# The tail of a one-core decoder layer: h kept in PSUM for the last three scatters, the last down-projection in a bank of its own, and the final norm worked bank by bank

**Trace summary.** One profiled execution on the slowest core, in us unless ns is written; L12 is line 12 of the kernel. 1 busy time (PEld: TensorE's weight loads), 2 busy tenths in 40 slices (PEclk: granted clock), 3 DMA queues, 4 the chain that ended last, 5 costly groups with the idle time before them and its releaser, 6 DMA issues.

```text
span 1268.2 us, 17143 instructions
## 1 busy us (share of the span) xinstructions
PE 1157.0 (91%) x7193; PEld 594.8 (47%) x7193; DVE 452.5 (36%) x771; ACT 242.6 (19%) x339; POOL 11.9 (1%) x31
## 2 busy tenths in 40 slices
PE   8999999999999999888888888888888888888885
PEld 7998987888633343333333333333333333333322
DVE  5663547666532232222222222332222222222324
ACT  5444545554301010100000000000010000000001
POOL 2000000000000000000000000000000000000000
PEclk9999999999999999999999999999999999999998
DMA  9455333367799999999999999999999999999994
GB/s 289 169 198 189 128 135 140 139 265 285 315 429 427 426 429 428 429 428 428 428 428 428 429 428 428 429 427 429 428 429 427 429 427 429 429 429 428 426 427 168
DMA packets 57085, 456.91 MB, mean 360 GB/s; under 512 B 6397, under 2 KB 8585, under 8 KB 32442
## 3 DMA queue, kind: packets, MB, share of 16 engines
q1 hardware_dynamic: 56472, 454.30, 86.5%
q10 hardware_dynamic: 578, 2.10, 0.4%
HBM read 455.34 MB, written 1.05 MB: 360 GB/s over the span
## 4 chain that ended last, share of the span: by engine, by line
PE 48%; DMA 47%; DVE 2%; ACT 1%; issue 1%; SPq 0%; ACTq 0%; DVEq 0%
PE ps L1230 47%; DMA ring<-in_w_up_dram 36%; DMA arena<-in_w_up_dram 11%; DMA arena<-in_ln_w_dram 0%; PE ps L1374 0%; PE ps L1638 0%; ACT w_split L506 0%; PE ps L1249 0%; PE ps L1576 0%; DVE h_sb L1145 0%; DVE w_split L760 0%; DVE h_sb L1224 0%; DVE arena L919 0%; PE ps L1480 0%; PE ps L1340 0%
## 5 line engine op out<-in xcount | busy, mean ns | idle before, releaser
L1230 PE MATMUL ps<-ring,arena 128*64 128x512 f32 x2304 | 515.2, 595 | 66.7 <-DMA ring<-in_w_up_dram 66.7
L1230 PEld LDWEIGHTS ps<-ring,arena 128*64 128x64 f32 x2304 | 158.2, 137 | 394.3 <-issue 265.0
L1230 PE MATMUL ps<-arena 128*64 128x512 f32 (+3 forms) x932 | 203.9, 551 | 24.2 <-DMA arena<-in_w_up_dram 21.9
L1153 DVE TENSOR_SCALAR arena<-ps 128x512 f32<-128x512 f32 x32 | 22.1, 692 | 500.7 <-PE ps L1230 500.7
L760 DVE TENSOR_TENSOR w_split<-ring,w_split 128x2048 fp32r<-128x2048 f32 x48 | 109.8, 2291 | 110.2 <-ACT w_split L506 110.1
L1230 PEld LDWEIGHTS ps<-arena 128*64 128x64 f32 (+2 forms) x932 | 77.3, 146 | 136.9 <-issue 90.1
L697 ACT ACTIVATE arena<-arena 128x512 f32<-128x512 f32 x32 | 20.2, 631 | 563.7 <-DVE arena L1153 563.7
L1230 PE MATMUL ps<-w_split,x_split 128*128 128x512 f32 x528 | 123.4, 392 | 0.5 <-ACT arena L538 0.5
L1230 PEld LDWEIGHTS ps<-w_split,x_split 128*128 128x128 f32 x528 | 98.5, 188 | 21.2 <-issue 1.2
L506 ACT ACTIVATE w_split<-ring 128x2048 fp32r<-128x2048 f32 x48 | 91.6, 1910 | 64.5 <-PE ps L1230 58.5
L1230 PE MATMUL ps<-x_split,w_split 128*128 128x256 f32 x768 | 94.2, 284 | 0.0
(11 more groups left out here) (223 smaller groups left out, 597.9 us busy)
## 6 DMA issues: line engine op xcount, KB each, us to landing
ring<-in_w_up_dram SPq DMA_DIRECT2D x96, 2048.0 KB, 34.8
ring<-in_w_down_dram SPq DMA_DIRECT2D x47, 2048.0 KB, 35.3
arena<-in_w_up_dram SPq DMA_DIRECT2D x32, 2048.0 KB, 34.8
ring<-in_w_in_dram SPq DMA_DIRECT2D x18, 2048.0 KB, 7.8
arena<-in_w_down_dram SPq DMA_DIRECT2D x16, 2048.0 KB, 35.3
ring<-in_w_proj_b_dram SPq DMA_DIRECT2D x2, 2048.0 KB, 7.8
ring<-in_w_out_dram SPq DMA_DIRECT2D x2, 2048.0 KB, 12.6
ring<-in_w_in_dram SPq DMA_DIRECT2D x2, 1024.0 KB, 8.8
```

What stands on the lines that cost most here:

```text
L1153: dve.tensor_scalar(glu_c, ps[0][:, :], LIMIT, None, ALU.min).then_inc(glu_ok, 1)
L1230: return pe.matmul(dst, lhsT, rhs, start=start, stop=stop, skip_group_check=True)
```

**Starting point.**

| What | Busy, us | Share of the span |
|---|---|---|
| PE matmuls | 1157.0 | 91% |
| DVE | 452.5 | 36% |
| ACT | 242.6 | 19% |
| weight queue, share of 16 DMA engines | | 86.5% |

**Computes.**

```python
D_MODEL, SEQ, N_EXPERTS, TOP_K, D_FF = 1024, 256, 32, 4, 1024

def rms_norm(x, w):
    x32 = x.astype(jnp.float32)
    y = x32 * lax.rsqrt(jnp.mean(x32 * x32, axis=-1, keepdims=True) + RMS_EPS)
    return (y * w.astype(jnp.float32)).astype(x.dtype)

def moe_ffn(h, w_router, b_router, w_up, b_up, w_down, b_down):
    ...
    def expert_block(args):
        xb, e = args
        hu = xb @ w_up[e] + b_up[e]
        x_glu = jnp.minimum(hu[:, :D_FF], SWIGLU_LIMIT)
        x_lin = jnp.clip(hu[:, D_FF:], -SWIGLU_LIMIT, SWIGLU_LIMIT)
        act = x_glu * jax.nn.sigmoid(SWIGLU_ALPHA * x_glu) * (x_lin + 1.0)
        return act @ w_down[e] + b_down[e]
    yb = lax.map(expert_block, (xin, block_e)).reshape(n_rows, d)
    y = jnp.zeros((n_tok, d), h.dtype).at[row_tok].add(yb * row_w[:, None].astype(h.dtype))
    return y.reshape(bsz, seq, d)

    h = h + moe_ffn(rms_norm(h, ln2_w), w_router, b_router, w_up, b_up, w_down, b_down)
return rms_norm(h, lnf_w)
```

**Modification.** In the pass over the last four experts, ACT and DVE split h into two fp32r pieces, and PE puts both into banks 6, 7, 4 and 5 by products with an identity matrix, between the chunks of the last up-projection. The scatters of the last three experts accumulate on these banks; the additions into h in SBUF for them are gone. The last down-projection writes bank 1, and the last y has a buffer of its own, so this product comes ahead of the scatter of the expert before it. The gate's transposes of the last two experts go to banks 2 and 0. In the final norm ACT squares each bank with a running sum, DVE multiplies each by the norm's weights and then by the inverse root, and four stores of half the width go out.

```diff
--- before.py
+++ after.py
...
+        y_last = nc.alloc_sbuf_tensor_at("y_last", [P, 2, 512], F32R, offset=arena_at + 4 * 2048)
+        h_high = nc.alloc_sbuf_tensor_at("h_high", [P, TT, D], F32R, offset=arena_at)
+        h_low = nc.alloc_sbuf_tensor_at("h_low", [P, TT, D], F32R, offset=xnT_at)
+        ident_r = moe_r("ident_r", [P, P], P)
...
+        SUM_BANK, Y_BANK, HOT_BANK = (6, 7, 4, 5), (3, 1), (2, 0)
...
                 act.activation(actT, ps[2][:, :], ACT.Copy).then_inc(actT_ok, 1)
+                if last_pair and not last:
+                    act.wait_ge(xin_ps, at_n(2))
+                    act.wait_ge(scat_ok, i * (4 * UNROLL) + 4 * u)
+                    act.activation(ident_r[:, :], ident[:, :], ACT.Copy).then_inc(ident_r_ok, 1)
+                    for q in range(4):
+                        cols = slice((q % 2) * 512, (q % 2) * 512 + 512)
+                        act.activation(h_high[:, q // 2, cols], h_sb[:, q // 2, cols], ACT.Copy).then_inc(h_high_ok, 1)
                 if not last:
                     sigmoid(at_n(2))
...
+                if last:
+                    act.activation(warm[:, 0:1], epsc[:, 0:1], ACT.Sqrt).then_inc(root_warm, 1)
                 act.wait_ge(chunk_used, i * TURN_CHUNKS + down_end(u, last))
                 act.wait_ge(selT_out, at_n(1))
-                act.activation(y_split[:, 0, :], ps[3][:, :], ACT.Copy, scale=g_slot[:, u % 2:u % 2 + 1])\
+                act.activation((y_last if last else y_split)[:, 0, :], ps[Y_BANK[int(last)]][:, :], ACT.Copy,
+                               scale=g_slot[:, u % 2:u % 2 + 1])\
                    .then_inc(y_out, 1)
 
             sigmoid(1)
@@ -715,17 +736,32 @@
                 for u in range(UNROLL):
                     expert_act(i, u)
             for u in range(UNROLL):
-                expert_act(last_turn, u, last=u == UNROLL - 1)
-
-            for t in range(TT):
+                expert_act(last_turn, u, last=u == UNROLL - 1, last_pair=u >= UNROLL - 2)
+
+            def last_square(q, piece):
+                act.wait_ge(sum_ps, q + 1)
+                act.activation(at(piece * 512, 512), ps[SUM_BANK[q]][:, :], ACT.Square,
+                               accum_out=ssq4[:, q // 2, q % 2:q % 2 + 1]).then_inc(last_sq, 1)
+
+            def last_square_root(t):
                 act.wait_ge(last_ssq, t + 1)
                 act.activation(rstd[:, t:t + 1], ssq[:, t:t + 1], ACT.Sqrt, bias=epsc[:, 0:1], scale=1.0 / D)\
                    .then_inc(last_root, 1)
+
+            last_square(0, 0)
+            act.wait_ge(scaled_ok, 1)
+            last_square(1, 1)
+            last_square(2, 2)
+            last_square_root(0)
+            act.wait_ge(scaled_ok, 3)
+            last_square(3, 3)
+            last_square_root(1)
             out_v = out[0].rearrange("(t p) c -> p t c", p=P)
-            for t in range(TT):
-                act.wait_ge(out_ok[t], 1)
-                act.dma_start(out_v[:, t, :], h_sb[:, t, :]).then_inc(stored, 16)
-            act.wait_ge(stored, 16 * TT)
+            for q in range(4):
+                cols = slice((q % 2) * 512, (q % 2) * 512 + 512)
+                act.wait_ge(out_ok, q + 1)
+                act.dma_start(out_v[:, q // 2, cols], h_sb[:, q // 2, cols]).then_inc(stored, 16)
...
                 choose_gated(at_n(0))
+                if last_pair and not last:
+                    for q in range(4):
+                        cols = slice((q % 2) * 512, (q % 2) * 512 + 512)
+                        dve.wait_ge(h_high_ok, q + 1)
+                        dve.tensor_tensor(h_low[:, q // 2, cols], h_sb[:, q // 2, cols],
+                                          h_high[:, q // 2, cols].bitcast(F32), ALU.subtract).then_inc(h_low_ok, 1)
                 if not last:
                     dve.wait_ge(chunk_used, i * TURN_CHUNKS + up_end(u))
                     glu_half()
-                add_last_share(i, u, (0, 1))
+                if not last_pair:
+                    add_last_share(i, u, (0, 1))
                 if not last:
                     hidden(at_n(2), i * (PER_DVE * UNROLL) + PER_DVE * (u + 2))
                 if not last_pair:
                     dve.wait_ge(xin_ps, at_n(3))
                     gathered(u % 2)
-                add_last_share(i, u, (2, 3))
+                    add_last_share(i, u, (2, 3))
                 one_hot_T(at_n(1), u % 2)
                 dve.wait_ge(y_out, at_n(1))
-                dve.scalar_tensor_tensor(out=y_split[:, 1, :], in0=ps[3][:, :], scalar=g_slot[:, u % 2:u % 2 + 1],
-                                         in1=y_split[:, 0, :].bitcast(F32), op0=ALU.mult, op1=ALU.subtract)\
+                y = y_last if last else y_split
+                dve.scalar_tensor_tensor(out=y[:, 1, :], in0=ps[Y_BANK[int(last)]][:, :],
+                                         scalar=g_slot[:, u % 2:u % 2 + 1],
+                                         in1=y[:, 0, :].bitcast(F32), op0=ALU.mult, op1=ALU.subtract)\
                    .then_inc(y_ok, 1)
...
-            def last_squares(t):
-                dve.wait_ge(scat_ok, last_turn * (4 * UNROLL) + (4 * UNROLL + 2 * t + 2))
-                dve.tensor_tensor_reduce(at(t * D, D), h_sb[:, t, :], h_sb[:, t, :], 1.0, 0.0, ALU.mult, ALU.add,
-                                         ssq[:, t:t + 1]).then_inc(last_ssq, 1)
-
             def last_inverse(t):
                 dve.wait_ge(last_root, t + 1)
                 dve.reciprocal(rstd[:, t:t + 1], rstd[:, t:t + 1]).then_inc(last_rstd, 1)
 
-
-            add_scattered(0, last_turn * (4 * UNROLL) + (4 * UNROLL + 1))
-            add_scattered(1, last_turn * (4 * UNROLL) + (4 * UNROLL + 2))
-            last_squares(0)
-            add_scattered(2, last_turn * (4 * UNROLL) + (4 * UNROLL + 3))
+            def scaled(q):
+                cols = slice((q % 2) * 512, (q % 2) * 512 + 512)
+                dve.wait_ge(sum_ps, q + 1)
+                dve.tensor_tensor(h_sb[:, q // 2, cols], ps[SUM_BANK[q]][:, :], lnf[:, cols], ALU.mult).then_inc(scaled_ok, 1)
+
+            def mean_square(t):
+                dve.wait_ge(last_sq, 2 * t + 2)
+                dve.tensor_reduce(ssq[:, t:t + 1], ssq4[:, t, 0:2], AX_X, ALU.add).then_inc(last_ssq, 1)
+
+            def normed(q):
+                part = h_sb[:, q // 2, (q % 2) * 512:(q % 2) * 512 + 512]
+                dve.tensor_scalar(part, part, rstd[:, q // 2:q // 2 + 1], None, ALU.mult).then_inc(out_ok, 1)
+
+            dve.wait_ge(lnf_in, 16)
+            scaled(1)
+            dve.wait_ge(last_sq, 1)
+            scaled(0)
+            mean_square(0)
+            scaled(3)
+            dve.wait_ge(last_sq, 3)
+            scaled(2)
             last_inverse(0)
-            add_scattered(3, last_turn * (4 * UNROLL) + (4 * UNROLL + 4))
-            last_squares(1)
-            dve.wait_ge(lnf_in, 16)
-            for t in range(TT):
-                if t:
-                    last_inverse(t)
-                dve.wait_ge(last_rstd, t + 1)
-                dve.scalar_tensor_tensor(out=h_sb[:, t, :], in0=h_sb[:, t, :], scalar=rstd[:, t:t + 1], in1=lnf,
-                                         op0=ALU.mult, op1=ALU.mult).then_inc(out_ok[t], 1)
+            dve.wait_ge(last_rstd, 1)
+            dve.wait_ge(scaled_ok, 2)
+            normed(0)
+            mean_square(1)
+            normed(1)
+            last_inverse(1)
+            dve.wait_ge(last_rstd, 2)
+            dve.wait_ge(scaled_ok, 4)
+            normed(2)
+            normed(3)
...
+            def h_kept(q):
+
+                pe.wait_ge(h_low_ok, q + 1)
+                t, cols = q // 2, slice((q % 2) * 512, (q % 2) * 512 + 512)
+                mm(ps[SUM_BANK[q]][:, :], ident_r[:, :], h_high[:, t, cols], True, False)
+                mm(ps[SUM_BANK[q]][:, :], ident_r[:, :], h_low[:, t, cols], False, False)
+
+            def share_kept(par, y, piece, t):
+
+                for half in range(2):
+                    rows = slice(half * CAP, half * CAP + CAP)
+                    ins = mm(ps[SUM_BANK[2 * t + half]][:, :], selT[rows, par, t * P:t * P + P], y[rows, piece, :],
+                             False, y is y_last and piece == 1)
+                    if y is y_last and piece == 1:
+                        ins.then_inc(sum_ps, 1)
...
+                    if between is not None:
+                        between(c)
...
+                if last:
+                    pe.wait_ge(selT_out, at_n(0))
...
-                    up(i, u + 1, up_end(u) - UP_CHUNKS)
+                    if last_pair:
+                        pe.wait_ge(scat_ok, i * (4 * UNROLL) + 4 * u)
+                        pe.wait_ge(selT_ok, at_n(1))
+                        pe.wait_ge(ident_r_ok, 1)
+
+                        def between(c):
+                            if c:
+                                h_kept(c - 1)
+                            if c == UP_CHUNKS - 1:
+                                h_kept(c)
+
```

(34 more changed lines are left out.)

**Forecast.** Weight loads bound the kernel until about 1239 us, then a chain of waits between PE, ACT and DVE. DVE ending 2.7 us earlier and a last store of 2.7 instead of 3.1 us sum to 3.1: 1267.6 us, range 1265.6 to 1269.3.

**After the run.** About level: a run takes 0.49% less time than it did.

The changed kernel takes 1264.69 us (median of 5 runs, 1263.4 to 1264.73) against 1270.73 us before (5 runs, 1269.71 to 1271.14): ratio 0.9951, 95% interval 0.9941 to 0.9962, or 6.0 us less. The profiled run took 1264.69 us; its span is 1262.9 us, against 1268.2. From 1000 to 1200 us the stream of expert weights is as it was, 428 to 429 GB/s in both traces.

The account below looks back on a forecast made before the run.

Parts of the forecast that it names:

- the size of DVE's tail: Final norm: squares on ACT, scalings on DVE, some 5.8 us from 1256.5; DVE ends near 1262.4, 2.7 us earlier.
- the identity products: Last up-projection: eight at 0.23 us, half in idle time, four (0.9 us) after the last chunk; next y copy 0.5 us later.
- further scatter products: Before the last piece: twelve at 0.18 us, 2.2 us against 1.57 us waiting for y; first full sum near 1256.3, 0.8 earlier.
- The last down-projection ahead of the scatter: Not behind both scatters: of 2.2 us from transposes to second scatter's end 0.5 remain; ends about 1.2 us earlier, at 1253.7.
- The last store: Kernel's end: store half as large, so 3.1 us from the last scaling to the end become about 2.7.
- The way to slower: Tail: ACT-DVE hand-overs per bank, four store issues and Sqrt table loaded twice more (1.28 us) give 1274 us; slower 0.04.

**Why the prediction was right in direction and too small.**

The prediction was 3.1 us less, 1267.6 us, with a range down to 1265.6; measured were 6.0 us less, 1264.69 us. Faster was right; the time lies 0.9 us below the range. The step that failed is the size of DVE's tail: its mechanism held, but it was to shorten by 1.9 us and shortened by 2.91. Two smaller terms had a wrong mechanism: 0.5 us for the identity products, where 0.05 was measured, and 0.4 us for further scatter products, where the stage got 0.13 us shorter.

**The main cause** is that DVE and the waits for it bounded most of the last 25 us, and the change takes much of both away. With the final norm alone put back as it was, the kernel took 1267.65 us against 1270.07 for the old one (changed: 1264.69), and DVE's tail was 7.67 us instead of 4.89. The other large part, 1.89 us between the last two copies of y (ACT's copies of an expert's output out of PSUM), comes from scatters that accumulate in PSUM, with the down-projection moved ahead of them. With the eight scatter products put back ahead of the last down-projection 1.27 of it stayed. With the early down-projection alone, and DVE still adding each quarter into h, the copies lay 1.90 us closer too, but the waits for the additions came behind them, and the kernel took 1270.46 us against 1270.07, no gain.

**The tail of the norm was the largest mis-sized term.** The prediction gave DVE some 5.8 to 5.9 us from the first finished sum to its end, 1.9 less than the 7.80 before; it took 4.89. The mechanism was right: squares to ACT, half-width scalings on DVE. But the last scalings were set at 0.4 to 0.6 us and took 0.44 to 0.49, the four multiplications out of PSUM were set at 2.8 us in all and took 2.6, and some 1.0 us was left for small steps and hand-overs, of which 0.5 was needed. DVE took the second bank with no gap behind the first (two in 1.30 us), since ACT's square of it (0.60 us) ended in time, and no gap in its whole tail is longer than about 0.15 us. With squares on ACT but the old scaling the tail was 6.09 us, so the squares bring 1.6 and the scaling 1.2. The Trainium skill, in "VectorE: DVE Perf Modes", section "The perf-mode tier table (the rule you actually need)", gives a `tensor_scalar` on fp32 in SBUF twice the rate of a `tensor_tensor`. The trace agrees in direction, though not with a factor of two: 0.44 us for 512 columns, against 0.64 for half of the old two-tensor instruction of 1.28 us for 1024.

**The identity products.** The prediction said that the chunk of weights at 1239.45 us sets the pace, that four shares (scatter products) stand behind it, and that the copy of y comes 0.5 us later. It came 0.05 later. Both premises were wrong. In the old timeline the 0.48 us of waiting stood in the weight-load row, while the 32 products of that down-projection ran on for 7.03 us without a gap, as long as the last down-projection took:

```profile
1236.27 7.03 PE L1230 MATMUL ps<-ring,arena 128*64 128x512 f32 x32
...
1239.47 0.38 PEld L1230 LDWEIGHTS ps<-ring,arena 128*64 128x64 f32 x4 [0.48 <-DMA ring<-in_w_down_dram]
```

So the load did not hold PE. PE's own queue did, with 1.0 us of waiting for DVE, and 0.9 us of products took its place. And in the changed kernel the four shares run at 1238.58 us, ahead of that chunk's products at 1239.24 and not behind them, so they would add nothing even where the chunk is waited for. With the products left out, PE did wait for that chunk and only 0.32 us was gained.

**The last down-projection ahead of the scatter.** Forecast 1.7 us between the two copies of y, measured 1.89. The stretch that the forecast counted, from the gate's transposes to the down-projection's first product, fell from 2.35 us to 0.61. This step held.

**Twelve scatter products before the last sum** were put at 0.18 us each, 2.2 us, which would have outlasted the 1.57 us of waiting for y and, by the prediction's own sum, made the stage from the last copy of y to DVE's tail 0.4 us longer. (It named 1256.3 us for the first full sum but let the tail start at 1256.5; its 0.8 us earlier goes with the second.) Instead it got 0.13 us shorter (2.17 us). Eight products take 1.19 us where four take 0.73, so a further product costs 0.115 us. The 0.18 us were the 0.73 shared out over four, with the run-out of the last in them. Eight of the extra products fit whole into the wait for the two pieces of y: with them put ahead of the down-projection the stage took 2.16 us, the same. The products come in pairs on the two halves of 64 partitions. The Trainium skill, in "TensorEngine Tiling (Array Packing)", section "Key Properties", says that different tiles can load weights and multiply in parallel. The trace agrees, as identity products over all 128 partitions start 0.23 us apart, twice as much.

**The last store.** The prediction took 0.4 us off, for half the bytes. The time from DVE's last end to the end stayed (3.13 before, 3.17 after): the results now come faster than DMA takes them, and the stream runs on without a gap at 374 GB/s. With two stores it was 3.42 us, so the split is worth 0.25 us, but against the new, denser results and not against the old kernel.

**The way to slower** did not occur. One table load of 1.28 us was there, at 1245.95 us, inside the down-projection when ACT had nothing to do, and squaring brought no second one.

In the traces these terms add up to 4.84 us, which alone would give 1265.9 us, inside the range. The rest of the 6.0 us is not the work of the changed code as far as the traces show: 0.46 us lie ahead of it in these two traces (0.53 us at 1101 us already), and the old kernel's profiled run lay 0.81 us under its median. What moves these is open. The old kernel's median was 1270.73 us in the first five runs and 1270.07 us over nineteen later ones, so the change is worth between 4.8 and 6 us.

**What to carry to other kernels.**

Where PE, ACT and DVE work in turn at the end of a kernel, try to accumulate in PSUM what DVE would add between two products; here only then did it pay to start the last large product earlier. A move that shortens one stage can hand its wait to the next, so judge it by the end. Take from DVE in the tail what ACT can do from the same bank, and split the last instructions so that no small step stands behind a long one. A wait in the weight-load row need not be a wait of PE: look whether the products themselves run on. And price a further small product by the difference of a long row and a short one, not by a row's time shared out.

**What was not expected of the hardware.**

Products over 64 partitions, in pairs on the two halves, cost 0.115 us each in a longer row, against 0.23 us for 128 partitions. DVE was hardly held up by ACT reading other PSUM banks at the same time: its copies of two banks took 1.29 us with ACT idle (norm put back as before) and 1.31 us beside ACT's squares (squares on ACT, scaling as before). The output of 1.05 MB bounds the end of this kernel at 374 GB/s once its parts are ready within 2 us.
